# Router, experts and gated tail worked token by token instead of channel by channel

**Trace summary.** The page is one execution under the profiler, slowest core; times in us unless marked ns, Lnnn a source line. Parts: engine busy times, 40 slices in busy tenths (PEclk is TensorE's granted clock), DMA queues, the critical chain, the costliest instruction groups (busy, mean ns, idle before and its releaser), DMA issues.

```text
span 3061.6 us, 40527 instructions
## 1 busy us (share of the span) xinstructions
PE 2897.9 (95%) x16366; PEld 2145.8 (70%) x16366; DVE 965.6 (32%) x1416; ACT 937.8 (31%) x1599; POOL 817.6 (27%) x637
## 2 busy tenths in 40 slices
PE   6999889999999999999988989999999899999998
PEld 4887668887888888878767768888744744444443
DVE  3505551123111111160553123212487222232324
ACT  3226442123221122232643233222465221211131
POOL 2323223334222222443313454444410200000011
PEclk7999999999999999999999999999999899999999
DMA  5114321111111221112422222232220479999940
GB/s 207 66 66 161 109 91 62 62 62 44 67 60 57 69 69 52 66 56 80 148 80 74 89 97 83 84 102 87 98 88 28 200 309 402 408 401 409 400 192 28
DMA packets 60024, 406.49 MB, mean 133 GB/s; under 512 B 6992, under 2 KB 7392, under 8 KB 15872
## 3 DMA queue, kind: packets, MB, share of 16 engines
q1 hardware_dynamic: 57744, 396.91, 34.7%
q0 software_dynamic: 1872, 6.72, 0.6%
q10 hardware_dynamic: 288, 1.16, 0.1%
HBM read 402.66 MB, written 2.10 MB: 132 GB/s over the span
## 4 chain that ended last, share of the span: by engine, by line
PE 81%; issue 8%; DVE 4%; POOL 3%; ACT 3%; DMA 1%; POOLq 0%; SPq 0%; DVEq 0%; ACTq 0%
PE ps L618 44%; PE ps L1116 7%; PE ps L1139 4%; PE ps L842 3%; POOL half_slots L1706 3%; PE ps L869 3%; PE ps L823 3%; PE ps L1158 2%; PE ps L1186 2%; PE ps L649 2%; PE ps L1082 2%; PE ps L628 2%; PE ps L676 1%; PE ps L1006 1%; DVE expert_parts L2444 1%
## 5 line engine op out<-in xcount | busy, mean ns | idle before, releaser
L618 PE MATMUL ps<-h_parts,half_slots 128*128 128x512 f32 (+1 forms) x5520 | 1066.1, 355 | 15.1 <-POOL half_slots L1706 14.6
L618 PEld LDWEIGHTS ps<-h_parts,half_slots 128*128 128x128 f32 x5520 | 905.7, 189 | 173.0 <-issue 13.8
L1706 POOL TENSOR_TENSOR half_slots<-ring,half_slots 128x1024 fp32r<-128x1024 f32 (+3 forms) x276 | 590.8, 2141 | 1098.5 <-ACT half_slots L1251 1098.2
L1251 ACT ACTIVATE half_slots<-ring 128x1024 fp32r<-128x1024 f32 (+3 forms) x276 | 263.3, 955 | 1243.9 <-PE ps L618 1231.6
L618 PE MATMUL ps<-hidden_parts,half_slots 128*128 128x512 f32 (+1 forms) x1584 | 305.1, 355 | 0.0
L618 PEld LDWEIGHTS ps<-hidden_parts,half_slots 128*128 128x128 f32 x1584 | 261.0, 188 | 43.6
L618 PE MATMUL ps<-y_parts,half_slots 128*128 128x512 f32 (+1 forms) x1152 | 229.8, 360 | 9.9 <-DVE y_parts L2045 9.7
L1116 PE MATMUL ps<-second_block,scratch 128*64 128x512 f32 x1024 | 223.3, 594 | 1.4 <-ACT scratch L1636 0.9
L618 PEld LDWEIGHTS ps<-y_parts,half_slots 128*128 128x128 f32 x1152 | 193.3, 192 | 44.4 <-issue 11.7
L1116 PEld LDWEIGHTS ps<-second_block,scratch 128*64 128x64 f32 x1024 | 74.6, 137 | 142.7 <-issue 142.7
L2098 DVE TENSOR_TENSOR first_block<-ps,first_block 128x768 f32<-128x768 f32 (+1 forms) x44 | 36.3, 825 | 429.7 <-PE ps L618 413.7
(11 more groups left out here) (335 smaller groups left out, 3141.9 us busy)
## 6 DMA issues: line engine op xcount, KB each, us to landing
second_block<-experts SPq DMA_DIRECT2D x192, 1024.0 KB, 9.0
ring<-stream SPq DMA_DIRECT2D x138, 1024.0 KB, 4.8
ring<-stream SPq DMA_DIRECT2D x16, 768.0 KB, 4.2
ring<-stream SPq DMA_DIRECT2D x16, 640.0 KB, 3.9
ring<-stream SPq DMA_DIRECT2D x16, 512.0 KB, 3.6
mod_head_low<-stream SPq DMA_DIRECT2D x6, 1024.0 KB, 19.6
first_block<-bias POOLq DMA_DIRECT2D x16, 384.0 KB, 4.2
second_block<-w_gate SPq DMA_DIRECT2D x4, 1024.0 KB, 7.9
```

What stands on the lines that cost most here:

```text
L618: last = nc.tensor.matmul(ps[s % 2][:, a:b], part(x, s)[:, k, :], parts[y][:, tile + k, a:b], start=start and k == 0 and n == 0, stop=stop ...
L1251: act.activation(part(0, s), raw_half(s), ACT.Copy).then_inc(hi_done, 1)
L1706: nc.gpsimd.tensor_tensor(part(1, s), raw_half(s), part(0, s).bitcast(fp32), ALU.subtract)\
```

**Timings so far.**

- median time: 3066.17 us
- profiled execution, its time / its span: 3063.44 us / 3061.6 us
- busy share of TensorE, VectorE, ScalarE, GpSimd: 95%, 32%, 31%, 27%
- granted TensorE clock over the span: 0.972
- 2420 to 2440 us: TensorE busy, granted clock: 17.55 of 20 us, 0.53
- 2440 to 2460 us: TensorE busy, granted clock: 10.76 of 20 us, 0.66
- 2500 to 2550 us (expert loop): TensorE busy, granted clock, DMA share: 49.85 of 50 us, 1.00, 1.00
- last expert pair added to `X`: 2961.8 us

**Reference program.**

```python
x = x + concatenate([y_conv, y_lru]) @ w_out          # 1024 x 1024
hf = rmsnorm(x, g_ffn)
eid, gate = hier_route(hf, w_group, b_group, w_expert, b_expert)   # 4 groups x 8 experts, top 2 of the best group
# for each token and each of its 2 experts:
#   y = (silu(hf @ w1[e]) * (hf @ w3[e])) @ w2[e];  x += gate * y   (D_EXPERT = 512)
x = x + routed_experts(hf, eid, gate, w1, w3, w2)
e = rmsnorm(p @ w_ple, g_ple_proj)                    # 512 x 256 by 256 x 1024
pg = sigmoid(rmsnorm(x, g_ple) @ w_ple_gate)          # 1024 x 1024
x = x + pg * e
return rmsnorm(x, g_final)
```

**Modification.** While `w_out2` runs, each finished tile of `X` gets its share of the logits (from the plain `X` with a router matrix that holds the gain) and is turned to rows of tokens, `XTK`, between the matmuls of the next tile. The norm is one number per token: a scalar per partition for the rows, and a factor on the logits. The products for `e` run during the routing instead of in the tail, and their mean squares come out of ScalarE's accumulator. Six of the twelve first expert slots are loaded during `w_out2`. The expert loop scatters blocks of 128 tokens by 512 channels into `XTK`; the gain `g_ffn` is put on the gathered tokens as they are kept. The tail goes by four blocks of 128 tokens: turn, gain, gate product with the tokens as stationary side, sigmoid with the norm as scale, final norm and store of rows.

```diff
...
+            sp.wait_ge(xr_ok, 8)
+            sp.dma_start(WP, w_ple.rearrange("p (a n) -> p a n", n=NL)).then_inc(p_in, 16)
+            sp.dma_start(PTT, pT.rearrange("p (a n) -> p a n", n=NL)).then_inc(p_in, 16)
+            for q in (2, 3, 7, 8, 9, 10):
+                sp.dma_start(MR[:, q, :], experts[0, q]).then_inc(m_load[q // 2], 16)
             sp.wait_ge(steps, 2 * N_STREAM)
-            for q in range(12):
+            for q in (0, 1, 4, 5, 6, 11):
...
-            sp.wait_ge(m_steps, 12 * total)
+            sp.wait_ge(m_act, total)
             for q in range(4):
                 sp.dma_start(MR[:, q, :], w_gate[q]).then_inc(pg_in, 16)
-            for k in range(KD):
-                sp.wait_ge(x_upd, 9 + k)
-                sp.dma_start(out[k * P:(k + 1) * P, :], X[:, k, 0:NL]).then_inc(xo, 16)
+            sp.wait_ge(m_g, total)
+            sp.dma_start(MR[:, 4, :], gain_rows).then_inc(pg_in, 16)
...
+            def logits(m):
+                pe.wait_ge(evac["V"], evacuated("V", out2 + m))
+                for c in range(4):
+                    last = nc.tensor.matmul(ps[3][:, c * 64:c * 64 + NR], X[:, m, c * P:(c + 1) * P], WR[:, m, :],
+                                            start=m == 0 and c == 0, stop=m == KD - 1 and c == 3)
+                last.then_inc(rl, 1)
+            def turn_x(m):
+                if m >= 2:
+                    pe.wait_ge(xt_k, m - 1)
+                for c in range(4):
+                    last = nc.tensor.transpose(ps[m % 2][:, NL + c * P:NL + (c + 1) * P], X[:, m, c * P:(c + 1) * P], ident)
+                last.then_inc(xt_t, 1)
+            def woven(j):
+                def at(k):
+                    if j == 0:
+                        pe.wait_ge((mix_loc, mix_lo)[k // 4], k % 4 + 1)
+                    if j and k == 4:
+                        if j == 1:
+                            pe.wait_ge(small_q, LAYERS + 2)
+                        logits(j - 1)
+                        turn_x(j - 1)
+                    if j == KD - 1 and k == KD - 1:
+                        sum_seven(4, NL)
+                return at
             for j in range(8):
-                s = s0 + j
+                s = out2 + j
                 wait_half(s)
-                product(s, MIX, NL, ready=(lambda k: pe.wait_ge((mix_loc, mix_lo)[k // 4], k % 4 + 1)) if j == 0 else None)
-            spread_sum(4, NL)
-            pe.wait_ge(r_in, 32)
-            pe.wait_ge(h2, 8)
-            for c in range(4):
-                for k in range(KD):
-                    last = nc.tensor.matmul(ps[3][:, c * 64:c * 64 + NR], H[:, k, c * P:(c + 1) * P], WR[:, k, :],
-                                            start=k == 0, stop=k == KD - 1)
-            last.then_inc(rl, 1)
-            for c in range(3):
+                product(s, MIX, NL, ready=woven(j))
+            logits(KD - 1)
+            turn_x(KD - 1)
+            sum_last(4, NL)
+            pe.wait_ge(p_in, 32)
+            def e_product(c):
+                bank = ps[c % 3]
                 if c < 2:
-                    wait_half(2 * N_STREAM + c)
-                for k in range(KD):
-                    last = nc.tensor.transpose(ps[c][:, k * P:(k + 1) * P], H[:, k, c * P:(c + 1) * P], ident)
-                last.then_inc(ht, 1)
+                    pe.wait_ge(xt_k, 7 + c)
+                elif c == 2:
+                    pe.wait_ge(rooted, 5)
+                else:
+                    pe.wait_ge(e_sq, 1)
+                for h in range(2):
+                    for k in range(2):
+                        last = nc.tensor.matmul(bank[:, 512 * h:512 * h + 512], PTT[:, k, c * P:(c + 1) * P],
+                                                WP[:, 2 * k + h, :], start=k == 0, stop=k == 1)
+                last.then_inc(e_pe, 1)
+            e_product(0)
+            e_product(1)
...
+            e_product(2)
+            e_product(3)
             pe.wait_ge(htk_v, 8)
+            pe.wait_ge(e_sq, 4)
             pe.wait_ge(r_ok, 1)
...
-                        last = nc.tensor.matmul(scatter_bank(m), YP[x][:, m // 4, (m % 4) * P:(m % 4 + 1) * P], PICK,
+                        last = nc.tensor.matmul(scatter_bank(m), PICK[:, m // 2 * P:(m // 2 + 1) * P], YP[x][:, m % 2, :],
                                                 start=x == 0, stop=x == 1)
                     last.then_inc(m_sc, 1)
-            pe.wait_ge(p_in, 32)
-            pe.wait_ge(m_add, 8 * total + 4)
-            for m in range(KD):
-                if m >= 2:
-                    pe.wait_ge(e_sq, m - 1)
-                for k in range(2):
-                    last = nc.tensor.matmul(ps[m % 2][:, 0:NL], WP[:, k, m * P:(m + 1) * P], PTT[:, k, :],
-                                            start=k == 0, stop=k == 1)
-                last.then_inc(e_pe, 1)
-            spread_sum(5, NL)
-            for m in range(KD):
-                pe.wait_ge(e_sq, m + 1)
-                last = nc.tensor.matmul(ps[3][:, 0:NL], onesm, EQ[:, m, :], start=m == 0, stop=m == KD - 1)
-            last.then_inc(e_ms, 1)
-            for m in range(KD):
-                if m % 2 == 0:
-                    pe.wait_ge(pg_in, 64)
-                if m >= 2:
-                    pe.wait_ge(pg_a, m - 1)
-                w = MR[:, m // 2, :].rearrange("p (k n) -> p k n", n=256)
+            def turn_block(c):
+                pe.wait_ge(m_add, 8 * total + (2 * c + 2))
+                if c == 1:
+                    pe.wait_ge(m_w, total + 1)
+                if c >= 2:
+                    pe.wait_ge(b_x, 2 * (c - 2) + 2)
                 for k in range(KD):
-                    if m == 0:
-                        pe.wait_ge(h2, 9 + k)
-                    last = nc.tensor.matmul(ps[m % 2][:, 0:NL], w[:, k, (m % 2) * P:(m % 2 + 1) * P], H[:, k, 0:NL],
-                                            start=k == 0, stop=k == KD - 1)
-                last.then_inc(pg_pe, 1)
-            spread_sum(6, NL)
+                    last = nc.tensor.transpose(ps[2 + c % 2][:, k * P:(k + 1) * P], XTK[:, c, k * P:(k + 1) * P], ident)
+                    if k % 4 == 3:
+                        last.then_inc(b_t, 1)
+            turn_block(0)
+            turn_block(1)
+            pe.wait_ge(pg_in, 16 * 5)
+            for c in range(4):
+                for h in range(2):
+                    if c >= 2:
+                        pe.wait_ge(pg_a, 2 * (c - 2) + h + 1)
+                    elif h == 0:
+                        pe.wait_ge(m_add, 8 * total + 8)
+                    for k in range(KD):
+                        if h == 0 and k % 4 == 0:
+                            pe.wait_ge(b_x, 2 * c + k // 4 + 1)
+                        last = nc.tensor.matmul(ps[c % 2][:, 512 * h:512 * h + 512], XGT[c % 2][:, k, :],
+                                                MR[:, k // 2, (k % 2) * D + 512 * h:(k % 2) * D + 512 * h + 512],
+                                                start=k == 0, stop=k == KD - 1)
+                    last.then_inc(pg_pe, 1)
+                if c < 2:
+                    turn_block(c + 2)
...
+            act.wait_ge(xt_k, 8)
             for c in range(4):
-                if c == 3:
-                    for n in range(2):
-                        act.wait_ge(re1, n + 1)
-                        act.activation(rexp[n], rexp[n], ACT.Exp).then_inc(re2, 1)
-                act.wait_ge(ht, c + 1)
                 for q in range(2):
-                    act.activation(token_part(0, c, q), ps[c % 3][:, 512 * q:512 * q + 512].rearrange("p (a b) -> p a b", a=2),
-                                   ACT.Copy).then_inc(htk_a, 1)
+                    dst = token_part(0, c, q)
+                    act.activation(dst, token_rows(c, q, dst), ACT.Copy, scale=rms[:, c:c + 1]).then_inc(htk_a, 1)
+            for n in range(2):
+                act.wait_ge(re1, n + 1)
+                act.activation(rexp[n], rexp[n], ACT.Exp).then_inc(re2, 1)
+            for c in range(4):
+                act.wait_ge(e_pe, c + 1)
+                whole = ps[c % 3][:, :]
+                act.activation(X[:, 2 * c:2 * c + 2, 0:NL], whole.rearrange("p (a b) -> p a b", a=2), ACT.Copy)
+                if c:
+                    act.wait_ge(e_sq, c)
+                act.activation(JUNK, whole, ACT.Square, accum_out=ssq[:, 4 + c:5 + c]).then_inc(e_sq, 1)
...
-                act.activation(scr[:, 512:1024], ps[0][:, 512:1024], ACT.Copy).then_inc(m_xga, 1)
+                for k in range(4, KD):
+                    last = act.activation(scr[:, k * P:(k + 1) * P], ps[0][:, k * P:(k + 1) * P], ACT.Copy, scale=vcol("g_ffn", k))
+                last.then_inc(m_xga, 1)
...
+                    act.activation(PG[c % 2][:, 512 * h:512 * h + 512], ps[c % 2][:, 512 * h:512 * h + 512], ACT.Sigmoid,
+                                   scale=rss[:, c:c + 1]).then_inc(pg_a, 1)
+                    if h == 0:
+                        final_square(c, 0)
```

(157 more changed lines are left out.)

37 lines of the change are left out of this document (15 added, 22 removed).

**Effect.** New time over old: 0.986, so faster.

The kernel after takes 3021.53 us (median of four runs, 3019.68 to 3029.17) against 3066.24 us before. The ratio is 0.986, with a 95% interval from 0.9847 to 0.9872: 1.4% faster, 44.7 us. The profiled execution took 3019.68 us with a span of 3017.7 us, which is 43.9 us under the span before; the granted clock over the span is 0.985 instead of 0.972. The trace of the kernel after is that of the fastest of its four executions.

A forecast was written before the change was run, and what follows sets the result against it. TensorE was taken to bound the kernel nearly everywhere, a serial chain behind w_out2 and at the end. Net 10 us there, about 2 from the first gather and 33 to 34 in the tail, together 46: 3020 us, between 3008 and 3036.

The forecast's parts named there:

- Tail, e products, norm and mean squares: In the tail, 14.0 us of e products, 6 us of root and spread and 8.45 us of mean squares leave the path.
- The sum for the tail: Saving from the last addition to the kernel's end: 27.4 − 2 − 1 + 8.4, given as about 33 to 34 us.
- Start of the gate products: In the tail, they start about 1 us after the last addition instead of 28.4.
- Logits and turns in w_out2: 32 turns at 0.15 us and 64 logit passes, seven eighths of them, with the early sum, make w_out2 about 12 us longer.
- Rest of the routing: Behind w_out2, about 22.5 us remain of 44.3 to the first gather: about 4 us before the first logit, some 19 after.
- Net of the weaving: Shorter way from w_out2 to the first gather, less about 12 us longer w_out2: net 10 us saved.
- Gathers at full clock: With e products run inside the routing TensorE should keep its clock, so the first gather gains about 2 us more.
- Expert loop: It keeps its matmuls and should stay as it is, within a few us, though its DMA share is already 1.00.
- The strongest way to the other side: Later keeping and scatter add 3.5 us wait in each of 16 passes, 56 us: about 3076 us; slower had chance 0.02.
- End: Behind the last gate product, 16.4 us shrinks to about 8, with one sigmoid, two scalings and one store.

**Why the prediction was right in its total and where its terms were off.**

The forecast was 3020 us, and the kernel takes 3021.5 us. The main cause is that two stretches at the end were cut: between the last expert addition and the gate products of the tail, 28.4 us became 2.6, and the end behind the last gate product shrank from 16.5 to 7.4 us. That is 34.9 us, less 2.0 us by which the gate products got longer (1.7 us are turns between the blocks; the granted clock is 1.00 in both traces), of the 43.9 us by which the span fell. From the last inputs of `w_out2` to the first expert product 98.6 us became 87.5, another 11.1 us. These are the places that the forecast named. That the total came within 2 us is in part luck: terms missed by up to 3.2 us in both directions, and the four executions of the kernel after lie 9.5 us apart.

- **Tail, e products, norm and mean squares.** The forecast took the products for `e`, the spread of the norm and the mean squares off the path, and they are off. But it began from a serial chain and not TensorE as the bound there, and in the kernel before TensorE was busy for 26.2 of the 28.4 us between the last addition and the gate products: the gain is for the most part work of TensorE that was moved or dropped, and not waiting. With the `e` work alone put back in the tail, the gate products started 14.1 us after the last addition instead of 2.6, so the `e` work is 11.5 of the 25.8 us. The other 14.3 us, from 28.4 to 14.1, match what the kernel before has on its chain behind the `e` products: 5.9 us for the root and its spread by TensorE and 8.45 us for the mean square of `e` as ones products. Each of these two was read from that chain and not put back by itself; holding the gate products until the new norm was ready moved their start by only 2.1 us.
- **The sum for the tail.** The forecast wrote 27.4 − 2 − 1 + 8.4 and read it as 33 to 34 us. These terms give 32.8. The only 1 us that it named, until the gate products start, is already in the 27.4 (28.4 less 1), so it is taken off twice; taken off once, the sum is 33.8. Measured are 25.8 − 2.0 + 9.1 = 32.9 us.
- **Start of the gate products: a term too small.** Forecast 1 us after the last addition, measured 2.57. VectorE first finishes the picks and the next selection that the loop makes ahead of a pass that does not come (2950.83 to 2952.66), and only then puts the gain on the first block. The price of the step was read from the new code's operations alone, without what stands ahead of them on the same engine.
- **Logits and turns in w_out2: too dear.** Forecast 12 us more, measured 8.9 (46.2 us became 55.1 from the last inputs to the last product). At full clock a logit pass took 0.10 us and a turn 0.12, where the forecast had 0.15 for a turn. That figure was the busy time of a group of transposes divided by its count. In the kernel before a batch of four counts as busy for 0.60 us, but the next matmuls start 0.43 us behind its start, and on the chain it takes 0.44 us.
- **Rest of the routing: too cheap.** Forecast 22.5 us from `w_out2` to the gather, measured 25.7. The forecast let VectorE's chain end last; it would have let the gather go at about 2442.2, an estimate: the number of passes was ready at 2439.7, and the gather came 2.45 us behind that number in the kernel before. In fact ScalarE ends last: it keeps and squares the fourth block of `e` until 2444.5, because its product stands behind the position products on TensorE, and the gather starts at 2445.5. About half of the miss is the clock, which the forecast took to be kept: the second pair of `e` products took 8.64 us at a granted clock of 0.80, where it took 6.95 us at full clock with the loads of the first pair late. This miss and the one above nearly cancel, by luck.
- **Net of the weaving.** That the logits inside `w_out2` cost there what they save behind it was the forecast's view, and it stood: with all logits and turns in one piece behind `w_out2`, the way from its last inputs to the first expert product took 87.65 us instead of 87.46. Two runs with the weaving left in took 91.05 us there at lower clocks, so the equality holds to some 3 us only. The saving comes from the first logit no longer waiting for the norm (11.65 us before) and from logits at full clock (6.6 us for eight tiles; 13.9 us before, at a granted clock of 0.50).
- **Gathers at full clock: true of one trace of three.** Forecast 2 us. In the trace of the kernel after the gather itself took 3.93 us instead of 5.80, 1.9 less, but the stage up to the first expert product gained 1.3 (8.01 to 6.68 us), since ScalarE now keeps the gathered tokens in four pieces ahead of that product (1.39 us from the last turn, 0.84 before). And the clock is not sure: with the loads of the first pair all late, and with the gate products held for the norm, the routing has the same `e` products, and the stage took 9.48 and 9.49 us at a granted clock of 0.68 instead of 1.00, longer than the 8.01 us before. What TensorE did ahead of the gather in all three is the same: it stood idle for 3.03 us, in which ScalarE kept and squared the last block of `e`.
- **Expert loop.** Forecast unchanged, measured 498.64 us against 498.70. The strongest way to the other side, 3.5 us of new wait in each of 16 passes, did not come: ScalarE keeps the gathered tokens in four pieces of 0.37 us, and the loop hardly waits: TensorE is busy for 495.7 of its 498.6 us. With all twelve slots of the first pair loaded late, the loop took 498.51 us.
- **End.** Forecast about 8 us, measured 7.36 instead of 16.45. Read from the two chains, 2.8 of the 9.1 us are the spread of the root by TensorE with the step before it, and 4.0 are the final scaling, two pieces (1.4 us) instead of eight tiles (5.4 us). No run put the old end back.

**What to carry to other kernels.**

Moving work under a full engine saved nothing by itself here. What paid was to take work off TensorE where the path runs through it, and to put the products for `e` where TensorE waits: without them it is busy for 9.6 of the 23.4 us of the routing. Look for the waits that the work's place causes, and price each on the stretch where it ends last. A norm that is one number for each row of the output can be put on behind a product, so that sums, roots and spreads leave the path, but check what the deferral alone is worth: here 2 us, while the products for `e` that stood beside it were worth 11.5 us. When totals of single experiments scatter by several microseconds, cut each trace at the same pieces of work and compare the stretches, and where the clock differs, with a second run that has the same work there.

**What the runs showed of the hardware that was not expected.**

- The clock falls differently behind the same wait. In the kernel after, TensorE stood idle for 2.43 us ahead of the first 32 gate matmuls, and they took 13.97 us at a granted clock of 1.00. With all twelve slots of the first expert pair loaded behind `w_out2`, the same 32 behind 2.42 us of idle time took 15.67 us at 0.89, a mean over both levels (1.2 and 2.4 GHz). The Trainium skill, "TensorE: Matmul & The Clock Gate", Part 1, calls the count of matmuls at the low level at the start of one kernel run-variable. These two traces show the same near the end of two kernels whose code is the same at this place: 1.70 us lie between them.

The two windows, first of the kernel after, then of the kernel with late loads (the third number from the end is the granted clock):

```profile
2953.40:2967.37 13.97, 13.97 (x34) 6.27 (x35) 8.28 (x10) 3.35 (x7) 0.00 (x0) 1.00 0.00 1
```

```profile
2961.30:2976.97 15.67, 15.66 (x34) 6.87 (x35) 8.28 (x10) 3.35 (x7) 0.00 (x0) 0.89 0.00 1
```

- The same happens in the routing, from the last product of `w_out2` to the first gather and on to the first expert product: with the kernel after 25.68 + 6.68 us at clocks of 0.93 and 1.00, with the gate products held for the norm, an edit that comes later, 26.45 + 9.49 us at 0.86 and 0.68, though the work is the same. Together with the 3.7 to 4.9 us that the stretch ahead of it, changed in none of the four experiments, took longer in their traces, this is nearly as large as the spread of the kernel after, 3019.7 to 3029.2 us. That it is the cause of that spread was not shown, since only one of its executions has a trace.
- Whether half of the first expert pair is loaded during `w_out2` or all of it behind made no difference to the loop, although its DMA share is 0.95: 498.51 us with all loads behind, 498.63 us with half of them early.
- A switch of ScalarE's function table took 1.28 us, and the next activation started right behind it (3011.07 to 3012.36 us in the tail). Placed beside VectorE's two steps, as in the last block, it cost little: the two steps end at 3012.50, and the square that needs both starts at 3012.54.
